# Arena of the activations at a multiple of 512 bytes, state-space parameter table of six rows

### Which function is being tuned?

```python
def first_block(x, ...):
    for i in range(DEPTH):                       # DEPTH = 2
        h = pool_mixer(x, ...) if i % 2 == 0 else dilated_attention(x, ...)
        x = layer_norm(DEEPNORM_ALPHA * x + h, ...)
        x = layer_norm(DEEPNORM_ALPHA * x + sqrelu_mlp(x, ...), ...)
    return x

def _s5_group(u, lam_re, lam_im, log_dt, ...):   # what the parameter table serves
    dt = jnp.exp(log_dt)[:, None]
    mag = jnp.exp(lr * dt)
    abar_re, abar_im = mag * jnp.cos(li * dt), mag * jnp.sin(li * dt)
    nr, ni, den = abar_re - 1.0, abar_im, lr * lr + li * li
    zr, zi = (nr * lr + ni * li) / den, (ni * lr - nr * li) / den
    ...

def second_block(x, ...):
    h = h + concat(_rmsnorm(y_ssm), _rmsnorm(y_mla)) @ w_out[l]
    h = h + _conv_ffn(_rmsnorm(h), ...)
    return _rmsnorm(h, final_norm_w)
```

### Which lines change?

The start of the arena is rounded up to a multiple of 512 bytes instead of 32, and the table `par` has six rows of 32 instead of nine. The values that lay in rows 4 to 8 (`n_re`, `den`, `z_re`, `z_im`, `nz_im`) now take rows 1 to 5, over values that have been read by then. By the sizes of the tables the arena now begins at byte 133,632, 224 bytes lower than before. No instruction is added or taken away.

```diff
-        par = sb("par", [P, 9, 32])
+        par = sb("par", [P, 6, 32])
...
-        arena = (nc.sbuf_base + 31) // 32 * 32
+        arena = (nc.sbuf_base + 511) // 512 * 512
...
-            a_re, a_im, n_re, den, z_re, z_im, nz_im, na_im = (hop[:, 0, 0, :], hop[:, 0, 2, :], *(par[:, i, :] for i in (4, 5, 6, 7, 8)), hop[:, 0, 1, :])
+            a_re, a_im, n_re, den, z_re, z_im, nz_im, na_im = (hop[:, 0, 0, :], hop[:, 0, 2, :], *(par[:, i, :] for i in (1, 2, 3, 4, 5)), hop[:, 0, 1, :])
...
-                    z_re, z_im, nz_im = (par[:, i, 16 * hf + s0:16 * hf + s0 + 4].unsqueeze(2).to_broadcast([P, 4, 32]) for i in (6, 7, 8))
+                    z_re, z_im, nz_im = (par[:, i, 16 * hf + s0:16 * hf + s0 + 4].unsqueeze(2).to_broadcast([P, 4, 32]) for i in (3, 4, 5))
```

### What did one profiled run look like?

The page is one execution under the profiler, slowest core; times in us unless marked ns, Lnnn a source line. Parts: engine busy times, 40 slices in busy tenths (PEclk is TensorE's granted clock), DMA queues, the critical chain, the costliest instruction groups (busy, mean ns, idle before and its releaser), DMA issues.

```text
span 3730.5 us, 63615 instructions
## 1 busy us (share of the span) xinstructions
PE 3435.7 (92%) x27392; PEld 3375.0 (90%) x27392; DVE 2044.9 (55%) x1820; ACT 1442.8 (39%) x1174; POOL 197.6 (5%) x282
## 2 busy tenths in 40 slices
PE   7889999999989999789999999894766899999997
PEld 7889999999989999779999999783565899999997
DVE  7744555555544444345555555567485565656654
ACT  4334333344344444243344334431232344444442
POOL 1000000000000000000000000153520000000000
PEclk9999999999999999889999999997787999999999
DMA  5444545455434444324545545240112345555542
GB/s 218 171 146 151 185 182 180 180 182 186 172 114 163 160 166 165 141 102 180 181 182 185 183 180 191 101 143 34 74 68 107 142 181 181 184 184 181 180 180 79
DMA packets 87937, 584.21 MB, mean 157 GB/s; under 512 B 12624, under 2 KB 16784, under 8 KB 17680
## 3 DMA queue, kind: packets, MB, share of 16 engines
q1 hardware_dynamic: 87168, 581.15, 43.3%
q10 hardware_dynamic: 656, 1.38, 0.1%
HBM read 580.39 MB, written 2.10 MB: 156 GB/s over the span
## 4 chain that ended last, share of the span: by engine, by line
PE 86%; DVE 9%; ACT 3%; issue 1%; DMA 0%; POOL 0%; SPq 0%; ACTq 0%; DVEq 0%; POOLq 0%
PE ps L1410 27%; PE ps L1412 27%; PE ps L1411 27%; DVE wlo L797 2%; PE ps L1455 2%; ACT whi L397 1%; PE ps L1610 1%; ACT resid L443 1%; DVE rstd L822 1%; PE ps L1450 0%; DVE state L315 0%; DVE scan_room L313 0%; DVE scan_room L311 0%; DVE scan_room L310 0%; DVE scratch L831 0%
## 5 line engine op out<-in xcount | busy, mean ns | idle before, releaser
L797 DVE TENSOR_TENSOR wlo<-raw,whi 128x2048 fp32r<-128x2048 f32 (+2 forms) x572 | 1253.3, 2197 | 1447.5 <-ACT whi L397 1446.8
L397 ACT ACTIVATE whi<-raw 128x2048 fp32r<-128x2048 f32 (+2 forms) x572 | 1046.3, 1834 | 1782.1 <-PE ps L1412 1776.5
L1410 PE MATMUL ps<-x_pair,whi 128*128 128x256 f32 x5360 | 1528.1, 285 | 76.5 <-DVE x_pair L828 45.0
L1412 PE MATMUL ps<-x_pair,wlo 128*128 128x256 f32 x5360 | 1521.2, 284 | 0.0
L1411 PE MATMUL ps<-x_pair,whi 128*128 128x256 f32 x5360 | 1518.5, 283 | 0.0
L1410 PEld LDWEIGHTS ps<-x_pair,whi 128*128 128x128 f32 x5360 | 1018.3, 190 | 82.6 <-issue 75.5
L1411 PEld LDWEIGHTS ps<-x_pair,whi 128*128 128x128 f32 x5360 | 1022.9, 191 | 0.2
L1412 PEld LDWEIGHTS ps<-x_pair,wlo 128*128 128x128 f32 x5360 | 1018.4, 190 | 0.0
L1410 PE MATMUL ps<-hid_hi,whi 128*128 128x256 f32 x2624 | 743.2, 283 | 6.7 <-DVE hid_lo L1328 6.7
L1412 PE MATMUL ps<-hid_hi,wlo 128*128 128x256 f32 x2624 | 740.6, 282 | 0.0
L1411 PE MATMUL ps<-hid_lo,whi 128*128 128x256 f32 x2624 | 739.6, 282 | 0.0
(11 more groups left out here) (286 smaller groups left out, 2585.2 us busy)
## 6 DMA issues: line engine op xcount, KB each, us to landing
raw<-weights SPq DMA_DIRECT2D x548, 1024.0 KB, 4.8
resid<-x_t SPq DMA_DIRECT2D x4, 512.0 KB, 6.4
out<-scratch SPq DMA_DIRECT2D x4, 512.0 KB, 3.1
drive_tab<-ssm_drive SPq DMA_DIRECT2D x2, 512.0 KB, 5.6
read_tab<-ssm_read SPq DMA_DIRECT2D x2, 512.0 KB, 4.9
dist<-dist_table ACTq DMA_DIRECT2D x1, 576.0 KB, 13.8
raw<-weights SPq DMA_DIRECT2D x24, 8.0 KB, 4.4
const<-consts ACTq DMA_DIRECT2D x1, 365.5 KB, 7.5
```

The source lines that it names most:

```text
L397: act.activation(whi[:, s, 0:width], raw[:, s, 0:width], ACT.Copy).then_inc(hi_ready, 1)
L797: dve.tensor_tensor(wlo[:, s, 0:width], raw[:, s, 0:width], whi[:, s, 0:width].bitcast(F32), ALU.subtract).then_inc(lo_ready, 1)
L1410: pe.matmul(o, w_hi, x_hi, start=first, stop=False)
L1412: return pe.matmul(o, w_lo, x_hi, start=False, stop=last)
```

### What were the times without the change?

| | |
|---|---|
| time, median of 3 runs | 3733.59 us (3733.06 to 3735.11) |
| profiled execution: its own time, its span | 3732.28 us, 3730.5 us |
| mean granted clock of TensorE | 0.956 |
| PE busy, matmuls | 3435.7 us (92%), 27,392 |
| DVE busy | 2044.9 us (55%) |
| ACT busy | 1442.8 us (39%) |
| chain that ended last: PE, DVE, ACT | 86%, 9%, 3% |
| one chunk split (128x2048): ACT `whi`, DVE `wlo` | 1834 ns, 2197 ns |
| one float32 matmul pass of 256 columns, median | 379 ns |
| HBM read | 580.39 MB, 156 GB/s over the span |

### Faster or slower?

New time over old: 0.9956, so close to no change.

The kernel took 3717.58 us (median of 5 runs, 3712.24 to 3721.70) against 3733.06 us before (also a median of 5), a ratio of 0.9956 with a 95% interval of 0.9945 to 0.9967: 16 us, 0.4%, faster. The five runs lie 9.5 us apart, those of before 2.8 us. Of 27 executions of the kernel before that were timed beside the experiments, 24 took 3732 to 3736 us and three 3722.4, 3725.4 and 3729.2 us; no trace of such a one was kept, and why they were shorter is not known.

A forecast was written before the change was run, and what follows sets the result against it. TensorE was taken to bound the kernel; 22,500 matmuls times 8 ns (180 us), up to 13 ns (290 us), would come off 3733 us. Forecast 3550 us, range 3460 to 3740 us.

The forecast's parts named there:

- TensorE bounds the kernel: Whole kernel: TensorE instructions hold 86% of the chain of waits and it is busy for 92% of the span.
- DVE and ACT leave room: Each chunk of 48 matmuls (5.8 us): DVE's 2.2 us and ACT's 1.8 us leave room for the saving.
- 13 ns are not the 107 ns of 256 columns: Split-product matmuls: 120 ns apart, against 107 ns at a column per cycle at 2.4 GHz; 13 ns is something else.
- The step that failed: Moving rows of activations: the 8 ns above the weight load may come from starting off a boundary; aligning returns them.
- the term of 8 to 13 ns for each matmul: Split-product matmuls at full clock: 22,500 x 8 ns = 180 us saved, up to 22,500 x 13 ns = 290 us.
- some 22,500 matmuls at full clock: Split product of x and weights: the count that multiplies the saving, estimated from the mean clock of 0.956.
- a floor of 112 ns: Product with weights moving, half the columns: 0.67 us / 6 = 112 ns; the weight load alone may hold each matmul there.
- The evidence against an effect: Plain fp32 passes: 216 ns from resid and from an arena tile, no penalty, but half-rate reading could hide one.
- The way to slower: Weights and activations on like offsets meet in memory: 1 ns per matmul, 24 us, 3757 us; slower by over 0.2%: 0.14.

### Why was the prediction right about the direction and wrong about size and cause?

The cause of the 16 us is the distance between the weights and the activations in SBUF. TensorE streams the rows of one while it loads the tile of the other (after the change matmuls are busy for 3424.6 us of the span of 3719.9 us and weight loads for 3361.8 us), and the change moved the activations by 224 bytes, from 96 past the weights (modulo 256) to 128 past them. In the trace before, with 96, uninterrupted matmuls are 120.00 ns apart. In the trace after, with 128, they are 118.67 or 120.00 ns apart, and about half ran at 118.67. Half of 24,000 times 1.33 ns is 16 us, an estimate. In the profiled execution, the longest of the five, the gaps between matmuls at full clock became 17 us shorter in sum and longer gaps gave 6 us back, so that its span is 10.6 us below that of before. Alignment has no part in it. With the arena at the change's place and the weights 32 bytes further on, the kernel took 3734.4 us. With the arena back at its old unaligned place and the weights moved so that the distance was that of the change, it took 3710.4 us. With both at multiples of 512 it took 3734.1 us.

The direction came out right by luck. It was forecast from rows that no longer start off a boundary, and it came from a distance that nobody had chosen: the same aligned arena with other weight addresses gained nothing, in two kernels.

- The prediction said that TensorE bounds the kernel and that a saving on each matmul shows in full on the end. That was right: with the activations 320 bytes past the weights the mean gap fell by 2.49 ns, which over 25,900 gaps is 64 us, and the kernel took 3667.0 us, 67 us less. It also said that DVE and ACT leave room: right, PE stayed busy in that kernel at 118.0 ns for each matmul.
- The prediction said that of the 120 ns at full clock 13 ns are not the 107 ns of 256 columns: right. The Trainium skill, "TensorE: Matmul & The Clock Gate", section "Wait — 56ns, not 53.3ns?", states N / 2.4 GHz plus about 2.5 ns from one warm matmul to the next, from which 109 ns is an estimate for this shape. The float32r matmuls, each with a weight load, took 113.3 to 120.0 ns. A float32 pass of 256 columns took 216 ns, which is what the page's formula gives for 512 columns.
- The step that failed is that the time above the weight load comes from reading rows that start off a 64-byte boundary: "If they come from reading a row that starts off a boundary, the aligned arena gives them back", and with it the term of 8 to 13 ns for each matmul, 180 to 290 us. The boundary gives nothing back, and the new distance gave 1.33 ns on half of the matmuls. The count in the term, some 22,500 matmuls at full clock, was near: some 23,500 run uninterrupted in the trace before. A kernel with only the smaller table, whose rows still start 32 past a multiple of 64, was faster (3692.7 us) than the one with rows at a multiple of 512.
- The prediction read a floor of 112 ns, set by the weight load, from a product with half the columns. That product took the same 0.67 us for six gaps after the change:

```profile
2546.40 0.27 PE L1665 MATMUL ps<-whi,ckv_lo 128*128 128x128 f32 x1
...
2547.07 0.27 PE L1665 MATMUL ps<-whi,ckv_lo 128*128 128x128 f32 x1
```

  The lowest gap seen at any distance with 256 columns is 113.3 ns, near it. That the weight load sets this floor fits, and is not shown. The prediction took the whole way down from 120 for the address of one operand.
- The evidence against an effect was 216 ns for float32 passes from a tile outside the arena and from one inside, of which the prediction said that they could hide a penalty. That caution was right. By the kernel's addresses the first stands 96 past its stationary operand (modulo 256), the second 192, and both take 216 ns, while float32r matmuls take 120.0 ns at 96 and 113.3 or 117.8 ns at 192.
- The way to slower was that weights and activations on like offsets meet in the same part of the memory, at 1 ns for each matmul. It named the quantity that counts, their relative position, and got its effect wrong: with the change they are 128 apart (modulo 256) and the kernel became faster, and equal starts cost nothing against the kernel before, since both run at 120.0 ns.

The Trainium skill, "SBUF — State Buffer", section "Who interferes with whom", states that TensorE's two read ports, one for the moving operand and one for the weight load, are independent, and that TensorE never waits on anyone. That gives no reason for the distance to matter. The measurement differs: in a kernel where only TensorE worked, moving both addresses left the rate alone when the distance stayed (0 and 0, 128 and 128: both 120.0 ns), and moving one changed it between 113.3 and 120.0 ns. Whether it is at the ports that the two reads meet is not shown.

The longest stretches at 120.00 ns, 553 us in each MLP, begin and end at an interruption of some tens of ns. The kernel of matmuls alone does the same: at one pair of addresses one segment ran at 120.00 and the next three at 118.67. What inside TensorE settles into one rhythm or another, and why the distance selects which are open to it, was not tried and stays open.

### What carries over to other kernels?

Where PE is busy without a pause, compare the gap between starts with the columns over the clock; a rest (here 13 ns of 120) that stays when the tiles change may lie in part in the distance of stationary and moving operand modulo 256 bytes. Try that distance in steps of 32 bytes, moving either one, before rounding anything up: here, against 96, a distance of 64 gave 67 us with no instruction changed, 224 gave 41 us, 128 gave 16 us, and both operands at multiples of 512 gave nothing. This is measured for float32r matmuls of 128x128 by 256 columns alone. A gain that comes with a wider spread of times can be a hint of two rates, so read the gap stretch by stretch and not as one mean.

### What did the runs show of the hardware that was not expected?

- Gaps between float32r matmuls of 128x128 by 256 columns at full clock, each with its weight load: 120.0, 118.7, 118.3, 117.8, 117.4, 116.7 or 113.3 ns, by the distance of the operands modulo 256 bytes.
- A rate, once taken, holds for thousands of matmuls (4608 at 120.00 ns) and changes at an interruption as short as 30 ns. At 118.67 ns an MLP has such an interruption once in 384 matmuls, at 120.00 ns none. What makes it was not tried.
- At the lower clock the distance is not seen: the gap is 213.4 or 213.5 ns in the traces of all seven kernels, at distances of 0, 64, 96, 128 and 224 modulo 256, which is 256 columns at 1.2 GHz. PE's timeline after the change, at such a place:

```profile
2404.30 0.42 PE L1412 MATMUL ps<-x_pair,wlo 128*128 128x256 f32 x1
...
2406.22 0.41 PE L1412 MATMUL ps<-x_pair,wlo 128*128 128x256 f32 x1
```

  Nine gaps in 1.92 us.
- Shrinking one small table from 1152 to 768 bytes moved everything behind it down by 384 bytes, and by that alone the kernel gained 41 us.
